# Cross-attention stage: transposes by DMA instead of TensorE, the loop spread over three beats with its own PSUM banks

## What was changed

Three transposes leave TensorE and become DMA transposes issued by SP: the normed rows ahead of the query projection (t2), the probabilities (tp), and the normed rows ahead of the SwiGLU (t3). VectorE's three copies out of bank 7 go with them. Scores, softmax and the product with v lie in three beats (off 9, 10, 11) where they were in two, and the loop has 33 beats. Banks 4 and 5 hold only scores (and later SwiGLU); banks 6 and 7 hold both halves of the query projection, then the product with v. The output projection's two pairs are banks 0/1 and 2/3. The second norm's square of a tile (`m_n1`) comes a beat after the first's. The cross output projection begins at beat 15. The load of `w_cq` is issued at the end of the DeltaNet stage, the halves of `w_co` four beats later than before, and a tile of x is loaded after the transpose of the tile four ahead of it has been issued.

```diff
         Pb = [A.alloc("Pb%d" % i, [128, 4, 256], BF16) for i in range(2)]
-        PTb = [A.alloc("PTb%d" % i, [128, 2, 512], BF16) for i in range(2)]
+        PTb = [A.alloc("PTb%d" % i, [128, 8, 128], BF16) for i in range(2)]
...
-            return 2 if t % 2 and t < 7 else 0
+            return t % 2 if t < 14 else 0
...
         def pair_c(t):
-            return 0 if t % 2 and 5 <= t < 10 else 1
-        FILL = [(g_, p_) for g_ in range(25, 29) for p_ in (0, 2)] + [(29, 0), (29, 2), (29, 0), (30, 2), (30, 0), (30, 2)]
+            return 0 if t % 2 and 3 <= t < 10 else 1
+        def last_same(pair, t):
+            ks = [k for k in range(t) if pair(k) == pair(t)]
+            return ks[-1] + 1 if ks else 0
+        FILL = [(25, 0), (26, 0)] + [(g_, p_) for g_ in range(27, 33) for p_ in (0, 2)]
         NFI = len(FILL) // 2
...
-        def n2_off(t):
-            return 13 if t < 10 else 14
-        def n2_tiles(g):
-            return [t for t in range(NT) if t + n2_off(t) == g]
...
         def pe_mid(pe):
-            def tbank(kind, i):
-                n = TNO[(kind, i)]
-                if n:
-                    pe.wait_ge(m_te, n)
             for g in range(MB):
                 for h in fills(g, 0):
                     pe_fill(pe, h)
-                if on(g, 13):
-                    c_ = g - 13
+                if on(g, 11):
+                    u = g - 11
+                    pe.wait_ge(d_tp, 16 * (u + 1))
+                    pe.wait_ge(m_qa, min(u + 4, 16))
+                    pe.wait_ge(m_qv, min(u + 4, 16))
+                    if u:
+                        pe.wait_ge(m_oc, u)
+                    for dc in range(2):
+                        for mt in range(2):
+                            ins = pe.matmul(out=bank(6 + dc).rearrange("p (i q) -> p i q", i=4), lhsT=vc[:, mt, TS[2 * (u % 4) + dc]], rhs=PTb[u % 2].rearrange("p (i m) q -> p m i q", m=2)[:, mt], start=mt == 0, stop=mt == 1)
+                    ins.then_inc(m_v, 1)
+                if on(g, 15):
+                    c_ = g - 15
                     if c_ == 0:
                         pe.wait_ge(d_wco, 32)
+                        pe.wait_ge(m_s1, 14)
                     pe.wait_ge(m_oc, 4 * (c_ // 4) + 4)
-                    if c_ >= 10:
-                        pe.wait_ge(m_s2, c_)
-                    elif c_ >= 5:
-                        pe.wait_ge(m_s2, c_ - 1)
+                    if pair_c(c_) == 0:
                         pe.wait_ge(m_s1, 16)
-                    elif c_:
-                        pe.wait_ge(m_s2, c_)
+                    if last_same(pair_c, c_):
+                        pe.wait_ge(m_s2, last_same(pair_c, c_))
                     for c in range(8):
                         for hf in range(2):
                             ins = pe.matmul(out=bank(2 * pair_c(c_) + hf), lhsT=mixT[:, c, TS[c_]], rhs=wco[:, c, CS[hf]], start=c == 0, stop=c == 7)
                     ins.then_inc(m_c, 1)
-                if on(g, 15):
-                    t = g - 15
-                    pe.wait_ge(m_h2, t + 1)
-                    tbank("t3", t)
-                    for c in range(8):
-                        ins = pe.transpose(out=bankb(7)[:, c, :], in_=hb2[t % 2][:, TS[c]], identity=identb)
-                    ins.then_inc(m_t3, 1)
                 for h in fills(g, 1):
                     pe_fill(pe, h)
-                if on(g, 6):
-                    u = g - 6
+                if on(g, 7):
+                    u = g - 7
                     if u == 0:
                         pe.wait_ge(d_wcq, 16)
-                    pe.wait_ge(m_te, TNO[("t2", 4 * (u // 4) + 3)] + 1)
+                    pe.wait_ge(d_t2, 64 * (u // 4 + 1))
                     if u:
+                        pe.wait_ge(m_qa, u)
                         pe.wait_ge(m_qv, u)
+                    if u >= 4:
+                        pe.wait_ge(m_oc, u - 3)
                     mid_q(pe, u, 0)
+                    mid_q(pe, u, 1)
+                if on(g, 0):
+                    if g == 0:
+                        pe.wait_ge(d_wo, 48)
+                    if last_same(pair_o, g):
+                        pe.wait_ge(m_s1, last_same(pair_o, g))
+                    for c in range(8):
+                        for hf in range(2):
+                            ins = pe.matmul(out=bank(2 * pair_o(g) + hf), lhsT=mixT[:, c, TS[g]], rhs=wo[:, c, CS[hf]], start=c == 0, stop=c == 7)
+                    ins.then_inc(m_o, 1)
                 if on(g, 9):
                     u = g - 9
-                    pe.wait_ge(m_pn, u + 1)
-                    tbank("tp", u)
-                    for mt in range(2):
-                        for i in range(4):
-                            ins = pe.transpose(out=bankb(7)[:, 4 * mt + i, :], in_=Pb[u % 2][:, i, TS[mt]], identity=identb)
-                    ins.then_inc(m_tp, 1)
-                if on(g, 6):
-                    u = g - 6
-                    pe.wait_ge(m_qa, u + 1)
-                    mid_q(pe, u, 1)
-                if on(g, 9):
-                    u = g - 9
-                    pe.wait_ge(m_te, TNO[("tp", u)] + 1)
-                    for dc in range(2):
-                        for mt in range(2):
...
-                    u = g - 8
                     pe.wait_ge(m_qa, u + 1)
                     pe.wait_ge(m_qv, u + 1)
                     if u:
-                        pe.wait_ge(m_oc, u)
-                    else:
-                        pe.wait_ge(m_s1, 6)
+                        pe.wait_ge(m_p, u)
                     for i in range(4):
                         for dc in range(2):
                             ins = pe.matmul(out=pbig[2][:, 256 * i:256 * i + 256], lhsT=qcb[u % 4][:, dc, TS[i]], rhs=kcT[:, 2 * (u % 4) + dc, :], start=dc == 0, stop=dc == 1)
                     ins.then_inc(m_s, 1)
...
             i, nn, pr = h // 2, h % 2, FILL[h][1]
             if h == 0:
                 pe.wait_ge(m_s2, 10)
-                pe.wait_ge(m_te, TNO[("t3", 7)] + 1)
+                pe.wait_ge(d_t3, 128)
             if pr == 2:
-                pe.wait_ge(m_oc, 16)
+                pe.wait_ge(m_p, 16)
...
         def mid_q(pe, u, dc):
             for c in range(8):
-                ins = pe.matmul(out=bank(6), lhsT=wcq[:, c, TS[2 * (u % 4) + dc]], rhs=mixT[:, c, CS[u // 4]], start=c == 0, stop=c == 7)
+                ins = pe.matmul(out=bank(6 + dc), lhsT=wcq[:, c, TS[2 * (u % 4) + dc]], rhs=mixT[:, c, CS[u // 4]], start=c == 0, stop=c == 7)
             ins.then_inc(m_q, 1)
...
         def act_mid(act):
             for g in range(MB):
-                for t in n2_tiles(g):
-                    if n2_off(t) == 14:
-                        act_n2(act, t)
                 for h in fills(g, 0):
                     act_gate(act, h, bank(2 * FILL[h][1]), h + 1)
-                if on(g, 9):
-                    u = g - 9
+                if on(g, 1):
+                    t = g - 1
+                    act.wait_ge(m_o, t + 1)
+                    act_rms(act, pbig[pair_o(t)][:], 2 * (t % 4), m_a1, t)
+                if on(g, 11):
+                    u = g - 11
+                    act.wait_ge(m_v, u + 1)
+                    act.wait_ge(m_q, 8 * (u // 4) + 8)
+                    act.copy(out=mixT[:, 2 * (u % 4):2 * (u % 4) + 2, CS[u // 4]], in_=pbig[3][:].rearrange("p (a n) -> p a n", a=2)).then_inc(m_oc, 1)
+                if on(g, 10):
+                    u = g - 10
                     mx, nb = small[:, 32 + 4 * (u % 2):36 + 4 * (u % 2)], small[:, 40 + 4 * (u % 2):44 + 4 * (u % 2)]
                     act.wait_ge(m_mx, u + 1)
                     act.mul(out=nb, in_=mx, mul=-1.0 / 16).then_inc(m_nb, 1)
                     act.wait_ge(m_nb, u + 1)
                     if u >= 2:
-                        act.wait_ge(m_tp, u - 1)
+                        act.wait_ge(d_tp, 16 * (u - 1))
                     for i in range(4):
                         ins = act.activation(out=Pb[u % 2][:, i, :], in_=pbig[2][:, 256 * i:256 * i + 256], func=AF.Exp, scale=1.0 / 16, bias=small[:, 40 + 4 * (u % 2) + i:41 + 4 * (u % 2) + i], accum_out=small[:, 48 + 4 * (u % 2) + i:49 + 4 * (u % 2) + i])
                     ins.then_inc(m_p, 1)
-                if on(g, 1):
-                    t = g - 1
-                    act.wait_ge(m_o, t + 1)
-                    act_rms(act, pbig[pair_o(t)][:], 2 * (t % 4), m_a1, t)
-                if on(g, 13):
-                    t = g - 13
+                if on(g, 2):
+                    t = g - 2
+                    act.wait_ge(m_x1, t + 1)
+                    act_rms(act, x1[:, t, :], 8 + 2 * (t % 4), m_n1, t)
+                if on(g, 15):
+                    t = g - 15
                     act.wait_ge(m_c, t + 1)
                     act_rms(act, pbig[pair_c(t)][:], 16 + 2 * (t % 4), m_a2, t)
-                if on(g, 6):
-                    u = g - 6
+                if on(g, 7):
+                    u = g - 7
                     act.wait_ge(m_q, 2 * u + 1)
```

(173 more changed lines are left out.)

5 lines of the change are left out of this document (1 added, 4 removed).

## The computation

```python
mix = jnp.concatenate([attn_o, dn_o], axis=-1) @ w_out[l]
x = x + _rms_norm(mix, g_mix_post[l])
c = _memory_cross_attention(_rms_norm(x, g_cross_pre[l]), _rms_norm(mem, g_mem[l]),
                            w_cq[l], w_ckv[l], w_co[l])
x = x + _rms_norm(c, g_cross_post[l])
f = _swiglu(_rms_norm(x, g_ffn_pre[l]), w_gate_up[l], w_down[l])

def _memory_cross_attention(h, mem_n, w_q, w_kv, w_o):   # 4 heads of 256, 256 memory tokens
    ...
    p = jax.nn.softmax(jnp.einsum('bqhd,bkhd->bhqk', q, k) * (CROSS_HEAD_DIM ** -0.5), axis=-1)
    o = jnp.einsum('bhqk,bkhd->bqhd', p, v).reshape(b, s, D_MODEL).astype(h.dtype)
    return o @ w_o
```

## Baseline

| what | value |
|---|---|
| time, median of 3 | 1433.34 us (1433.31 to 1433.93) |
| profiled execution | 1431.96 us, span 1430.4 us (core 5, the slowest) |
| spans of the 8 cores | 1420.0 to 1430.4 us |
| PE busy | 1238.6 us, 87% |
| ACT busy | 666.0 us, 47% |
| DVE busy | 604.4 us, 42% |
| POOL busy | 484.0 us, 34% |
| mid stage on core 5 | 642 to 1008 us |

### Profiler output for the unedited kernel

One profiled execution on the slowest core, in us unless ns is written; L12 is line 12 of the kernel. 1 busy time (PEld: TensorE's weight loads), 2 busy tenths in 40 slices (PEclk: granted clock), 3 DMA queues, 4 the chain that ended last, 5 costly groups with the idle time before them and its releaser, 6 DMA issues.

```text
span 1430.4 us, 24430 instructions; the slowest of 8 cores (1420.0 to 1430.4 us)
## 1 busy us (share of the span) xinstructions
PE 1238.6 (87%) x8111; PEld 649.6 (45%) x8111; DVE 604.4 (42%) x1011; ACT 666.0 (47%) x1365; POOL 484.0 (34%) x394
## 2 busy tenths in 40 slices
PE   2798988999699988856877987698999999999997
PEld 1352224444377876642334443343444443444443
DVE  4682124454388888843455655433121111211111
ACT  3346945573299988843355654465111111111111
POOL 0472033331388899962312231121010121000022
PEclk9899989999899999977899999799999999999999
DMA  9985031410000000037711030312566212444011
GB/s 186 220 151 73 1 47 25 61 30 1 1 2 3 3 3 2 3 60 180 159 45 30 1 74 0 60 30 45 104 115 107 58 59 59 75 77 84 1 59 60
DMA packets 60295, 84.24 MB, mean 59 GB/s; under 512 B 29674, under 2 KB 42230, under 8 KB 60174
## 3 DMA queue, kind: packets, MB, share of 16 engines
q0 software_dynamic: 23872, 45.13, 19.9%
q1 hardware_dynamic: 36302, 37.54, 9.7%
HBM read 112.90 MB, written 8.59 MB: 85 GB/s over the span
## 4 chain that ended last, share of the span: by engine, by line
PE 58%; ACT 14%; issue 8%; POOL 8%; DVE 7%; DMA 3%; ACTq 0%; SPq 0%; POOLq 0%; DVEq 0%
PE pb L570 18%; PE pb L582 11%; PE pb L750 6%; PE pb L809 4%; ACT arena L1026 4%; PE pb L897 2%; POOL arena L1551 2%; ACT arena L993 2%; DVE arena L1348 2%; ACT arena L1048 2%; POOL arena L1608 2%; PE pb L675 1%; PE pb L693 1%; PE pb L901 1%; PE pb L404 1%
## 5 line engine op out<-in xcount | busy, mean ns | idle before, releaser
L570 PE MATMUL pb<-arena 128*128 128x512 bf16 x1184 | 257.6, 381 | 5.3 <-DVE arena L429 3.5
L570 PEld LDWEIGHTS pb<-arena 128*128 128x128 bf16 x1184 | 116.1, 98 | 146.7 <-issue 8.5
L1325 DVE TENSOR_TENSOR arena<-pb,arena 128x512 bf16<-128x512 f32 x88 | 57.4, 687 | 235.6 <-ACT arena L1022 235.5
L1022 ACT ACTIVATE arena<-pb 128x512 bf16<-128x512 f32 x88 | 48.4, 595 | 225.8 <-PE pb L570 210.7
L582 PE MATMUL pb<-arena 128*128 128x512 bf16 x704 | 152.3, 379 | 0.0
L1148 ACT CAST arena<-pb 128x512 bf16<-128x512 f32 x224 | 124.4, 604 | 15.2 <-PE pb L901 10.7
L897 PE MATMUL pb<-arena 128*128 128x128 bf16 x896 | 87.0, 220 | 23.6 <-DVE arena L1453 19.2
L582 PEld LDWEIGHTS pb<-arena 128*128 128x128 bf16 x704 | 68.9, 98 | 83.0
L1594 POOL DMA_DIRECT2D arena<-w_gu x40 | 21.6, 539 | 228.9 <-PE pb L570 200.7
L750 PE MATMUL pb<-arena 128*128 128x512 bf16 x384 | 87.6, 388 | 6.4 <-POOL arena L1504 6.4
L472 POOL TENSOR_TENSOR arena<-arena 128x1024 f32<-128x1024 f32 x16 | 37.5, 2342 | 151.4 <-DVE arena L429 151.4
(11 more groups left out here) (226 smaller groups left out, 2329.7 us busy)
## 6 DMA issues: line engine op xcount, KB each, us to landing
arena<-w_gu POOLq DMA_DIRECT2D x44, 512.0 KB, 5.9
arena<-x SPq DMA_DIRECT2D x32, 512.0 KB, 5.4
out<-arena SPq DMA_DIRECT2D x16, 512.0 KB, 2.7
arena<-w_inr POOLq DMA_DIRECT2D x5, 1024.0 KB, 17.8
arena<-w_ckv POOLq DMA_DIRECT2D x4, 1024.0 KB, 11.6
arena<-w_dn POOLq DMA_DIRECT2D x7, 512.0 KB, 8.8
arena<-w_cq POOLq DMA_DIRECT2D x1, 2048.0 KB, 19.7
arena<-w_co POOLq DMA_DIRECT2D x2, 1024.0 KB, 10.4
```

The source lines that it names most:

```text
L570: ins = pe.matmul(out=bank(B + 2 * a_ + nn), lhsT=w_[:, c, a_, :], rhs=h3T[:, c, CS[tg * 2 + nn]], start=c == 0, stop=c == 7)
```

## Forecast, written ahead of the run

The prediction took the mid stage's beats to be bound by a loop. TensorE work of 290.6 - 31 = 260 us plus 45 us idle gives about 305 us in place of 366, so 1372 us, range 1342 to 1404.

## Timing with the edit

Run time went down by 2.3%.

The changed kernel takes 1398.93 us (median of 9) beside 1433.32 us for the kernel before (median of 10): a ratio of 0.9767, with a 95% interval of 0.9751 to 0.9783. It is 34 us faster; the likeliest case of the prediction was 61 us. The profiled execution took 1403.43 us, its slowest core, core 3, 1401.9 us. The stage runs from the first matmul of the output projection to the first matmul behind the loop.

The account below looks back on a forecast made before the run.

Parts of the forecast that it names:

- the likeliest case of the prediction: Whole kernel: 61 us off, to 1372 us, from a mid stage of about 305 us in place of 366.
- forecast as untouched: Outside the mid stage: the rest of the kernel was to keep its time.
- That beats are bound by a loop and not by an engine's total: Mid stage before: a 15.07 us beat has 13.24 us of TensorE work, a later 13.00 us beat only 9.89.
- That 31 us of TensorE work go: Mid stage: three kinds of transposes leave TensorE, 11.0, 10.1 and about 10 us, so its work falls from 290.6 to 260.
- Beats of 9.5 to 10 us instead of 13.0, and 12.5 instead of 15.1 with the output projection: Mid stage: later beats need some 8.6 us of TensorE work and take 9.5 to 10; output projection beats about 12.5.
- That a DMA transpose lands in 3.5 us even beside loads and so hides: Mid stage: each DMA transpose lands in 3.5 us, well inside a beat, so TensorE does not wait for it.
- 45 us of idle time left: Mid stage: of 75 us TensorE idle, 45 stay for start, hand-offs, ScalarE's table loads and one more beat.
- The rival of the prediction: Mid stage: transposes beside weight loads take 12 us, tying 32 beats to about 13 us, some 1445 us; slower overall: chance 0.04.

## Afterwards

### Why the prediction was right in its direction and missed the size by 27 us

The prediction forecast 1372 us, from a stage of 305 us in place of 366; measured were 1398.93 us, and 324.8 us in place of 362.4 for the median core. Its range of 1342 to 1404 us holds the time. Of the 27 us, 23 lie in the stage, and 2.3 us in the rest of the median core, which was forecast as untouched.

**What made the kernel faster.** The loop no longer waits for its own banks and hand-offs. In the kernel before, scores, product with v and its copy took turns in banks 4 and 5, and a transpose, a copy by VectorE and the product stood in one beat; a later beat took 13.0 us with 9.9 us of TensorE work. In the changed kernel it takes 10.6 us with 8.8 us of work. With the transposes' matmuls put back (20.5 us of TensorE work, no waits) the kernel took 1407.6 us, still 1.8% under the kernel before: the stage was 10.3 us longer, so over a quarter of the 37.6 us came from TensorE's lighter load (that run put back 20.5 of the 27.1 us of busy time that had gone) and the rest, by subtraction, from the loop: its banks, its third beat and the waits for VectorE's copies that went. With only the DMA transpose of the probabilities put into the old loop, the kernel became slower by 1.2%, although TensorE had less to do. Most of that loss lay in the three beats at the loads of w_gu and w_dn (8.7 of 12.6 us on core 0); later beats clear of loads took 13.5 us in place of 13.0, and those with all three projections stayed at 14.6 to 15.6. So the DMA transpose without the new loop is no gain. What the new loop would give with TensorE's transposes, and how its part divides between banks and slack, was not tried.

**Step by step.**
- That beats are bound by a loop and not by an engine's total: right for the loop as a whole, by these two runs; in the changed kernel's beats with output and query projection it holds no more, as they grew from 10.1 to 11.45 us, by all of the work that was put back.
- That 31 us of TensorE work go: the same core was busy for 288.7 us before and 261.6 us after, 27.1 us less; with the loads spread the granted clock of the stage rose from 0.93 to 0.96, and the busy time was 258.9 us, 29.8 us less.
- Beats of 9.5 to 10 us instead of 13.0, and 12.5 instead of 15.1 with the output projection: nearly right. Undisturbed later beats average 10.2 us, the beat with output, query and cross output projection takes 12.1 us, and only one is left.
- That a DMA transpose lands in 3.5 us even beside loads and so hides: this is the step that failed. It does so in most beats: the median of the 48 in core 0's stage is 3.1 us. But behind four tiles of w_gu issued together, and behind the 2 MB of w_dn, it takes far longer: on the slowest core TensorE starts on the probabilities 13 us after their transpose was issued, having stood idle for 10.2 us, and then works at half clock for a while: its four matmuls take 1.87 us instead of 1.02. In the beat with w_dn the transpose of rows for the SwiGLU was issued at 875.9 us and the first SwiGLU matmul began at 892.6, after 10.7 us of idle time. The two beats take 18.0 and 22.4 us on core 0, not 10 to 12.
- So the term "45 us of idle time left" was mis-sized, and no row stood behind it: it was 59.8 us on core 0. With the loads of w_gu spread over four beats and w_dn moved behind the loop, the stage fell from 324.8 to 309.6 us; with w_co and two gain vectors spread too, to 305.6 us (46.1 us of idle time on core 0), which is the forecast stage. The first of these two edits changed nothing in the kernel before (364.0 us beside 362.4), so it is the transposes that the bursts hit, and not the kernel at large.
- The rival of the prediction, transposes of 12 us beside weight loads, is the mechanism behind most of the missing gain; it came in two beats and, weaker, in a third place at the first transposes (three of them landed after 8.1 us, the median, beside a load of w_co and the gain vectors), and not in every beat. The price that the prediction gave it, 1445 us, does not come out of its own sum: 32 beats of 13 us are 416 us in place of 366, and that is 1483 us.

The Trainium skill, in "DMA: Bandwidth & Descriptors", section "Queues, rings and completion order", says that each DMA engine takes turns between the queues that have work, a packet at a time. The trace shows the sizes and not the turns: in the 26 us around the first stall on the slowest core the transposes' queue moved 4261 packets and 1.06 MB while the loads' queue moved 576 packets and 2.10 MB. With turns by packet, a queue of small packets gets few bytes beside one of large packets. No run here changed the size of packets, so this explanation of the slow transposes is argued and not shown; that spreading the loads ends them is shown.

**A second loss that the prediction did not have.** In some beats VectorE's scaling of the rows for the SwiGLU now starts 0.2 us after GpSimd's residual add of the same beat, and takes 3.2 us instead of 1.3; over all its scaled rows the mean was 2.16 us on core 0, where the kernel before had 1.28. With this scaling moved ahead of the add the stage was 9.2 us shorter (315.6 us) and the mean 1.62 us. How much of the gain is the collision itself is not shown: that run also shifted the transposes against the load of w_dn, and its gain and that of the spread loads were not measured together, so they may not be added. The Trainium skill, in "SBUF — State Buffer", section "SBUF: two separate sides", describes the port pair that VectorE and GpSimd share as an exclusive lock, held for the whole instruction, which a VectorE operation with two SBUF inputs needs beside a GpSimd operation that reads SBUF. The trace agrees to within 0.2 us: with GpSimd first, VectorE took 3.22 us and GpSimd 2.34; with VectorE first, VectorE took 1.27 us and GpSimd 3.26.

**Open.** What the slower half of the later beats still waits for was not tried: with all loads spread, the product with v still waited 23.3 us for transposes over the loop, the longest wait 4.7 us (core 0).

### What to carry to other kernels

Taking a transpose off TensorE is no gain by itself: put as a DMA into its consumer's own beat it lost 1.2% here, most of it beside bulk loads, and as part of a loop with a beat for its landing and separate banks it belonged to a gain of 2.3%. Once a chain of small transfers runs through the DMA engines, every bulk load becomes part of its schedule: look at when the weight loads are issued, and spread them (2 MB at once cost about 6 to 8 us a time here, and nothing in the kernel without such transposes). When work is moved to another beat, look for what it now runs beside on a shared port.

### What the runs showed of the hardware that was not expected

- The issue of a DMA transpose itself, 1.22 us on SP's queue as a rule, took 8.52 us while 2 MB of loads were in flight. The next transpose on SP, whose rows were ready at 814.9 us, was issued at 821.4: it stood behind this issue until 818.1 us and then waited 3.2 us for the one of its own kind before it to land.
- After the stall of 10.2 us on the slowest core TensorE ran at half clock for a while: 20 matmuls of 512 columns took about 2.1 us more than at the full clock (1.87 and 4.86 us in place of 1.02 and 3.62). The granted clock over the two long beats of core 0 was 0.81 and 0.70, and 0.99 and 0.78 once the loads were spread.
- In later beats 24 more matmuls of 128 columns a beat cost 0.3 us a beat (10.2 to 10.5 us), and 1.3 us in the beats with output and query projection (10.11 to 11.45 us), where TensorE's one wait, 1.30 us for ScalarE, stayed as it was.
